# Roots of the differential heads' norm on columns of tokens, turned into rows by TensorE

### What is the reference?

```python
d_out = diff_attention(dq[..., 0, :], dq[..., 1, :], dk[..., 0, :], dk[..., 1, :], dv, lam)
d_out = (rms_norm(d_out, subln_g[l]) * (1.0 - lambda_init)).reshape(b, s, DIFF_HEADS * DIFF_V_DIM)
mix = jnp.concatenate([mla_out, d_out], axis=-1) @ w_out[l]
x = x + gate1[:, None, :] * mix
```

### Which lines change?

The sums of squares are now taken with the squares as the stationary operand and one column of ones as the moving one: a head gives four columns of 128 tokens. VectorE's scaling, ScalarE's root and VectorE's reciprocal act on these columns (12 for the first three heads, 4 for the last). TensorE then multiplies each column, broadcast to 128x128, by the identity, which puts its values along a row of every partition, and VectorE multiplies the head by that bank. The sums of the first three heads are issued ahead of the last attention product, and the rows of those heads ahead of the modulation columns; the rows of the fourth head follow the modulation columns.

```diff
--- before.py
+++ after.py
@@ -332,6 +332,7 @@
         lamin = A(21504, 256)
         SUBS = A(16896, 2048, 4)
         WOT = A(5120, 1024, 2)
+        sub_roots = small[:, 256:272]
         varc, var4, stdc, std4 = small[:, 128:136], small[:, 136:140], small[:, 140:148], small[:, 148:152]
 
 
@@ -972,22 +973,36 @@
                 last.then_inc(s["pt_full"], 1)
                 if t >= 5 and t % TT == 1:
                     outputs(t // TT - 1)
+
+            def sub_sums(first, n, bank):
+
+                pe.wait_ge(s["sub_squares"], first + n)
+                for h in range(first, first + n):
+                    for t in range(TT):
+                        last = nc.tensor.matmul(bank[:, 4 * h + t:4 * h + t + 1], SUBS[:, h, t * P:(t + 1) * P],
+                                                ones[:, 0:1], start=True, stop=True)
+                last.then_inc(s["sub_full"], 1)
+
+            def sub_rows(h):
+
+                for t in range(TT):
+                    last = nc.tensor.matmul(banks[(6, 7, 4, 5)[h]][:, t * P:(t + 1) * P],
+                                            sub_roots[:, 4 * h + t:4 * h + t + 1].to_broadcast([P, P]), ID,
+                                            start=True, stop=True)
+                last.then_inc(s["sub_full"], 1)
+
+            pe.wait_ge(s["exp_done"], 48)
+            sub_sums(0, 3, banks[4])
             outputs(7)
-
-            def sub_sums(h):
-
-                pe.wait_ge(s["sub_squares"], h + 1)
-                accumulate(banks[4 + h][:, :], [(ones[:, :], SUBS[:, h, :])]).then_inc(s["sub_full"], 1)
-
-            pe.wait_ge(s["pt_ready"], 32)
+            sub_sums(3, 1, banks[5])
+            pe.wait_ge(s["sub_var"], 2)
             for h in range(3):
-                sub_sums(h)
-
-
+                sub_rows(h)
             pe.wait_ge(s["pv_emptied"], 8)
-            sub_sums(3)
             pe.wait_ge(s["mod_biased"], 8)
             mod_columns("modcols2", [modb[:, i, :] for i in (2, 3, 4, 5)])
+            pe.wait_ge(s["sub_var"], 4)
+            sub_rows(3)
             pe.wait_ge(s["tile_low"], 4)
 
             def context_transposes(first):
@@ -1705,9 +1720,9 @@
             keep_pt(30)
             keep_pt(31)
             keep_outputs(7)
-            for h in range(4):
-                act.wait_ge(s["sub_var"], h + 1)
-                nc.scalar.activation(SUBS[:, h, :], SUBS[:, h, :], ACT.Sqrt).then_inc(s["sub_std"], 1)
+            for n, part in enumerate((slice(0, 12), slice(12, 16))):
+                act.wait_ge(s["sub_var"], 2 * n + 1)
+                nc.scalar.activation(sub_roots[:, part], sub_roots[:, part], ACT.Sqrt).then_inc(s["sub_std"], 1)
             for h in range(4, 8):
                 split_head(h)
             def keep_context(first):
@@ -2241,16 +2256,18 @@
                     inverse_sums(t - 1)
                 if t >= 18:
                     combine(t - 2)
+            for n, part in enumerate((slice(0, 12), slice(12, 16))):
+                dve.wait_ge(s["sub_full"], n + 1)
+                nc.vector.tensor_scalar(sub_roots[:, part], banks[4 + n][:, part], 1.0 / (P * (1 - LAMBDA_INIT) ** 2),
+                                        EPS / (1 - LAMBDA_INIT) ** 2, ALU.mult, ALU.add).then_inc(s["sub_var"], 1)
+                dve.wait_ge(s["sub_std"], n + 1)
+                nc.vector.reciprocal(sub_roots[:, part], sub_roots[:, part]).then_inc(s["sub_var"], 1)
             for h in range(4):
-                dve.wait_ge(s["sub_full"], h + 1)
-                nc.vector.tensor_scalar(SUBS[:, h, :], banks[4 + h][:, :], 1.0 / (P * (1 - LAMBDA_INIT) ** 2),
-                                        EPS / (1 - LAMBDA_INIT) ** 2, ALU.mult, ALU.add).then_inc(s["sub_var"], 1)
-            for h in range(4):
-                dve.wait_ge(s["sub_std"], h + 1)
-                then(nc.vector.reciprocal(SUBS[:, h, :], SUBS[:, h, :]))
+                dve.wait_ge(s["sub_full"], h + 3)
                 dve.wait_ge(s["pv_emptied"], 5 + h)
-                nc.vector.scalar_tensor_tensor(mixT[:, 4 + h, :], mixT[:, 4 + h, :], col(V_SUB, 0), SUBS[:, h, :],
-                                               ALU.mult, ALU.mult).then_inc(s["sub_ready"], 1)
+                nc.vector.scalar_tensor_tensor(mixT[:, 4 + h, :], mixT[:, 4 + h, :], col(V_SUB, 0),
+                                               banks[(6, 7, 4, 5)[h]][:, :], ALU.mult, ALU.mult
+                                               ).then_inc(s["sub_ready"], 1)
 
             def residual(stage, gate, XN=None):
```

### Where does the old version spend its time?

The page is one execution under the profiler, slowest core; times in us unless marked ns, Lnnn a source line. Parts: engine busy times, 40 slices in busy tenths (PEclk is TensorE's granted clock), DMA queues, the critical chain, the costliest instruction groups (busy, mean ns, idle before and its releaser), DMA issues.

```text
span 2036.3 us, 22123 instructions
## 1 busy us (share of the span) xinstructions
PE 1899.3 (93%) x8704; PEld 1223.9 (60%) x8704; DVE 751.0 (37%) x1548; ACT 614.0 (30%) x1115; POOL 633.4 (31%) x378
## 2 busy tenths in 40 slices
PE   5999988899999989989999899899899999999998
PEld 3544337633333333358888768644588578888886
DVE  5552265612222222252899305466421220000002
ACT  3112562311110110053124135366433342222213
POOL 0010432001110110054443234455443235546532
PEclk8999999989999999999999999999999999999999
DMA  9452013769999999953223421101132122322221
GB/s 394 170 208 84 35 36 114 300 279 418 428 427 428 427 427 428 427 201 120 108 83 97 131 83 53 62 22 32 63 114 85 40 93 83 115 93 83 106 101 62
DMA packets 89893, 359.33 MB, mean 176 GB/s; under 512 B 6939, under 2 KB 35995, under 8 KB 75212
## 3 DMA queue, kind: packets, MB, share of 16 engines
q1 hardware_dynamic: 86944, 352.80, 44.6%
q0 software_dynamic: 2304, 4.20, 0.6%
q10 hardware_dynamic: 556, 1.12, 0.1%
HBM read 356.46 MB, written 5.83 MB: 178 GB/s over the span
## 4 chain that ended last, share of the span: by engine, by line
PE 74%; DMA 14%; DVE 5%; ACT 3%; issue 2%; POOL 1%; SPq 0%; POOLq 0%; DVEq 0%; ACTq 0%
PE bank L750 14%; PE bank L752 14%; PE bank L751 14%; PE bank L725 11%; DMA slots<-in_w_expert_up 8%; PE bank L1129 7%; DMA slots<-in_w_expert_gate 4%; PE bank L1341 2%; PE bank L1361 2%; PE bank L881 2%; PE bank L1154 1%; PE bank L1330 1%; PE bank L1100 1%; ACT area L1933 1%; POOL low_r L2748 1%
## 5 line engine op out<-in xcount | busy, mean ns | idle before, releaser
L2748 POOL TENSOR_TENSOR low_r<-slots,high_r 128x2048 fp32r<-128x2048 f32 x82 | 379.1, 4625 | 523.5 <-ACT high_r L1571 523.4
L751 PE MATMUL bank<-xl_r,high_r 128*128 128x512 f32 (+1 forms) x832 | 322.0, 387 | 0.0
L750 PE MATMUL bank<-area_r,high_r 128*128 128x512 f32 x800 | 313.9, 392 | 6.1 <-POOL low_r L2748 6.1
L752 PE MATMUL bank<-area_r,low_r 128*128 128x512 f32 x800 | 312.2, 390 | 0.0
L1571 ACT ACTIVATE high_r<-slots 128x2048 fp32r<-128x2048 f32 x82 | 156.9, 1914 | 410.7 <-PE bank L752 404.3
L1129 PE MATMUL bank<-slots,area 128*64 128x512 f32 x992 | 229.8, 608 | 22.6 <-DMA slots<-in_w_expert_gate 15.6
L751 PEld LDWEIGHTS bank<-xl_r,high_r 128*128 128x128 f32 x832 | 157.8, 190 | 31.9 <-issue 0.5
L750 PEld LDWEIGHTS bank<-area_r,high_r 128*128 128x128 f32 x800 | 150.8, 189 | 38.0 <-POOL low_r L2748 6.3
L752 PEld LDWEIGHTS bank<-area_r,low_r 128*128 128x128 f32 x800 | 150.7, 188 | 31.4
L1129 PEld LDWEIGHTS bank<-slots,area 128*64 128x64 f32 x992 | 68.0, 139 | 168.4 <-issue 127.8
L2548 DVE SCALAR_TENSOR_TENSOR bank<-area,cols,bank 128x512 f32<-128x512 f32 x232 | 153.4, 747 | 0.0
(11 more groups left out here) (422 smaller groups left out, 2810.8 us busy)
## 6 DMA issues: line engine op xcount, KB each, us to landing
slots<-in_w_expert_down SPq DMA_DIRECT2D x32, 2048.0 KB, 16.5
slots<-in_w_expert_up SPq DMA_DIRECT2D x32, 2048.0 KB, 16.3
slots<-in_w_expert_gate SPq DMA_DIRECT2D x30, 2048.0 KB, 15.0
slots<-in_w_in SPq DMA_DIRECT2D x15, 2048.0 KB, 8.2
slots<-in_w_ada SPq DMA_DIRECT2D x11, 2048.0 KB, 12.2
slots<-in_ffn_in_w SPq DMA_DIRECT2D x22, 1024.0 KB, 6.6
slots<-in_ffn_out_w SPq DMA_DIRECT2D x5, 2048.0 KB, 7.8
slots<-in_w_out SPq DMA_DIRECT2D x4, 2048.0 KB, 7.8
```

Source lines behind the costliest of these rows:

```text
L750: nc.tensor.matmul(out, xh, yh, start=start and n == 0, stop=False)
L751: nc.tensor.matmul(out, xh, yl, start=False, stop=False)
L752: last = nc.tensor.matmul(out, xl, yh, start=False, stop=stop and n == len(pairs) - 1)
L2748: nc.gpsimd.tensor_tensor(low_half(m), raw_half(m), high_half(m), ALU.subtract).then_inc(s["w_low"], 1)
```

### How fast was the old version?

| | |
|---|---|
| median of three runs | 2038.43 us (2036.83 to 2039.19) |
| the profiled execution, its span | 2038.14 us, 2036.3 us |
| PE busy | 1899.3 us (93%) |
| DVE, ACT, POOL busy | 751.0, 614.0, 633.4 us |
| chain that ended last | PE 74%, DMA 14%, DVE 5%, ACT 3%, issue 2%, POOL 1% |

### What did the forecast say?

VectorE's reciprocals were taken to set the pace: 7.7 us of wait and low clock would go, but the projection would start at 318.9 instead of 313.64 us, saving about 2.8 us: 2035.5 us, range 2031.5 to 2039.5.

### What happened to the run time?

The kernel needs nearly the same time, 0.29% more.

The changed kernel took 2044.8 us (median of 11 runs, 2041.6 to 2050.17) against 2039.19 us for the kernel before in the same series (median of 11 runs, 2036.83 to 2044.3). The ratio is 1.0029, with an interval of 1.0019 to 1.0039: 0.0029 x 2039, some 6 us slower. Ratio and interval are taken over the fast runs, here all of them, and need not equal the quotient of the two medians. The profiled execution of the changed kernel took 2041.84 us, the second shortest of its eleven, with a span of 2040.0 us.

What follows compares the result with a forecast made beforehand.

Steps and rivals of the forecast that it cites:

- The four reciprocals of 3.34 us: VectorE after the attention: reciprocals over 128x512, 3.34 us each, become 12 and 4 columns wide, about 0.16 us.
- the 5.33 us that TensorE waited for VectorE inside the projection: Before the fourth token tile of the projection's first half: this wait and its 2.4 us of lower clock should go.
- the sums: Ahead of the last attention product: 24 one-column passes for three heads, at 0.117 us each, take 2.8 us.
- modulation columns: TensorE passes between the rows of three heads and the fourth head, ahead of the projection: 3.73 us.
- the way to slower: Low clock from 308 to 311 us, rows 4 us longer, projection 2.4 us again: 2042 us; slower by over 0.2%: 0.10.
- last attention product, to ScalarE's square behind it: End of the attention: the added sums push this product from 302.92 to about 304.4 us; ScalarE's last square follows.
- rows of three heads: TensorE ahead of the modulation columns, beginning at about 311.0 us: 24 passes at 0.13 us, 3.1 us.
- rows of the fourth head: TensorE behind the modulation columns: 1.0 us, putting the projection's start at about 318.9 us instead of 313.64.
- 48 matmuls of the projection's first half: Output projection on TensorE: at 0.2275 us each, ending at 329.8 us instead of 332.6.

### Why was the prediction wrong?

**The main cause.** The change was forecast to save 2.8 us and took about 6 us more, 1.0029 times the time before. The cause is the one-column form of the passes that sum the squares, above all of the 24 (12 f32 matmuls) for three heads ahead of the last attention product: behind them TensorE's granted clock falls from 2.4 to 1.2 GHz. The product then took 5.38 us, in two traces of the changed kernel and also in the kernel before with only these passes added. In the four traces without them ahead of it, it took 3.60 to 3.70 us. With the sums of all heads 128 columns wide, as many passes and about as long (2.92 us for 24), the product took 3.60 us, the stretch from the last transposes of the attention to the end of the projection's first half took 30.32 us instead of 35.07 and 33.60, and the kernel was at 1.0003 (0.9991 to 1.0014), no longer measurably slower. With the one-column sums moved behind the product it took 3.67 us, but the rows and the modulation columns then ran slow (5.05 and 4.37 us), and the kernel was at 1.0008 (0.9998 to 1.0018).

**What held.** The four reciprocals of 3.34 us became one of 0.23 and one of 0.18 us (some 0.16 forecast), and the 5.33 us that TensorE waited for VectorE inside the projection are gone. The passes themselves cost what was forecast: the sums 2.81 us against 2.8, and with the clock up the rows 2.87 (to the columns' start) against 3.1 and the modulation columns 3.66 against 3.73.

**The step that failed** is the one that priced the sums at their own 2.8 us, and all behind them at the full clock. The forecast did name a fall of the clock, but as the way to slower, at 10%, and behind the last product, from 308 to 311 us; it came at about 305 us, within that product. Times from start to start, in us:

| term | forecast | changed kernel | sums 128 columns wide |
|---|---|---|---|
| last attention product, to ScalarE's square behind it | 3.74 | 5.42 | 3.63 |
| rows of three heads | 3.1 | 4.37 | 2.87 |
| modulation columns | 3.73 | 4.93 | 3.66 |
| rows of the fourth head | 1.0 | 1.73 | 0.91 |
| 48 matmuls of the projection's first half | 10.9 | 12.09 | 12.62 |

The first four terms are 5.4 us longer in the changed kernel than with wide sums; the last gives 0.5 back. The forecast's 3.74 is what the kernel before shows (302.92 to 306.66 us). Of the 5.4 us the product has 1.8, and the 24 passes alone brought about nearly as much in the kernel before (5.41 us for this term instead of 3.74). The rest lies in the rows and columns, behind the 24 passes and the 8 of the fourth head; both were widened together, so no run tells which of them slowed the rows. How long the clock stays down varies as well: in the second trace of the changed kernel the rows of three heads took 2.87 us.

On such clocks the Trainium skill, page "TensorE: Matmul & The Clock Gate", section "What's actually happening", says that a hardware monitor sets the rate by how busy TensorE has recently been, between 1.2 and 2.4 GHz. The two levels agree with the passes here, 0.85 and 0.43 us apart. But by the profile TensorE was busy for 2.70 of the 2.70 us of the sums, and the clock fell behind them nevertheless: here a full busy time in the profile was no sign that the clock would stay.

**Two terms that the forecast did not have.** Even with wide sums the first matmuls of the projection, about nine, run at half rate, which takes some 1.7 us of the saving (12.62 against 10.9 in the table). It is not the one-column form of the modulation columns: with these 128 columns wide too the half rate stayed, and the stretch was 30.42 us. Its cause is open.

The second lies far behind, in the second block. In all six traces of kernels with more instructions than before, TensorE stops inside a row of 256 small matmuls, where it runs through in the kernel before (timeline of before, then of the changed kernel):

```profile
1146.24 7.28 PE L1273 MATMUL bank<-slots 64*64 64x62 f32 x256
1159.61 0.79 PE L750 MATMUL bank<-area_r,high_r 128*128 128x512 f32 x1 [6.09 <-POOL low_r L2748]
```

```profile
1150.03 5.93 PE L1288 MATMUL bank<-slots 64*64 64x62 f32 x205
1157.38 1.73 PE L1288 MATMUL bank<-slots 64*64 64x62 f32 x51 [1.42 <-issue]
1164.84 0.80 PE L751 MATMUL bank<-area_r,high_r 128*128 128x512 f32 x1 [5.73 <-POOL low_r L2765]
```

The stop is 1.2 to 1.8 us long. From the start of the row to the next matmul behind it, before takes 13.37 us, the changed kernel 14.81, and the other five 14.62 to 15.12: some 1.4 us in the changed kernel. The chain passes there through a weight transfer, which ends 8.9 to 9.4 us after the chain turns to it in the six, 7.67 before.

With the 24 passes alone added to the kernel before, the stop comes after 236 matmuls, with the 56 passes of the change after 205: the more instructions ahead, the earlier. The profile counts 61 packets of instructions on one queue in all of these kernels, 60 before. In each of the six such a packet, of 16 KB, ends within 0.4 us of the start of the stop, and TensorE goes on 1.3 to 1.5 us behind its end: in the changed kernel the packet is there from 1154.90 to 1155.99 us, the stop from 1155.96 to 1157.38. In the kernel before the packet ends at 1153.46 us, as the row does, and TensorE waits there for GpSimd until 1159.61 in any case. A load of instructions that moved out of a wait where it hid fits all seven traces; no run isolated it. The Trainium skill, page "Runtime: NRT & Kernel Launch", section "Instruction fetch mechanics", says that the sequencer fetches the next block of instructions itself while it executes, with the cost mostly hidden; if the stop is such a fetch, 1.2 to 1.8 us in one place were not.

**What stays open.** The two traced executions of the changed kernel took 3.7 and 2.6 us more than that of the kernel before (2041.84 and 2040.77 against 2038.14), and the stretch accounts for 3.1 and 1.6 us. But lateness comes and goes on the way: in the first of them TensorE was 2.65 us late behind the gather of the experts' rows, 1.43 at 457 us, 3.80 ahead of the row of small matmuls (1.55 of this from the half rate behind 64 passes that the last section tells of) and 5.23 behind it. Both executions are also the second shortest of their series, which reach 2050.17 and 2048.9 us. In the first series the four shortest runs had a mean granted clock of 0.986 or 0.987, the four longest of 0.981 to 0.983. So the clock was low for longer in the long ones; where, no trace shows, and that part of the 6 us is not assigned. With wide sums the stretch is 1.68 us shorter than before, and its trace shows the gain spent: TensorE began the row of small matmuls 0.31 us sooner than before and the work behind it 1.44 us later.

### What carries over to other kernels?

Turning a wide VectorE operation into a narrow one by moving work to TensorE is priced not only by the passes added, but by the clock behind them: here 24 passes with one moving column took 2.81 us, and the product behind them 1.7 us more than before. Where operands and bank allow it, make such passes wide if that costs next to nothing (here 128 columns, 2.92 us for 24 against 2.81), and read the granted clock by windows before and behind them. Widening does not mend every fall: with the modulation columns wide too the projection still began at half rate. When the longest wait of a stretch is removed, sum again what stands ahead of it on the other engine.

### What did the runs show of the hardware that was not expected?

Passes of one column do not always take the clock down. The 32 passes of the modulation columns (3.73 us) were followed by a full rate in the kernel before. And in the second block 64 passes of one column (2.03 us), the same in all kernels, were followed by half rate in three of the seven profiled executions and by full rate in four. The windows of the changed kernel and of the one with wide sums (stretch, its length, busy time and count of PE, PEld, DVE, ACT and POOL, granted clock, DMA share, GB/s; PEld is TensorE's weight loads) show one of each:

```profile
1116.00:1130.00 14.00, 14.00 (x111) 9.38 (x110) 14.00 (x22) 3.08 (x5) 4.59 (x1) 0.88 0.69 151
```

```profile
1116.00:1130.00 14.00, 14.00 (x109) 10.24 (x106) 14.00 (x22) 2.65 (x4) 4.63 (x1) 1.00 0.68 150
```

The half rate there takes 1.55 us (ScalarE waits 6.74 us behind it instead of 5.19). Even ahead of the change's first instruction the clock fell in two of the seven traces: the attention product at 295 us took 5.06 us in the changed kernel and 4.91 with the sums moved behind the last product, and 3.60 in the other five. So one trace can't price a fall of the clock of this kind; two of the changed kernel differed by 1.5 us in the same stretch.
